# The end of a decoder layer on one core: last expert pair in its own code, and another order and split of the final normalisation

**Trace summary.** How to read it: one execution, slowest core, us unless ns; L and a number is a source line. 1 busy time by engine, 2 the same in 40 slices (tenths; PEclk the granted TensorE clock), 3 DMA queues, 4 the chain that set the end, 5 groups by cost and what they waited for, 6 DMA issues and landing times.

```text
span 2530.8 us, 33615 instructions
## 1 busy us (share of the span) xinstructions
PE 2364.9 (93%) x13472; PEld 2026.2 (80%) x13472; DVE 1693.1 (67%) x2654; ACT 1219.2 (48%) x1517; POOL 357.9 (14%) x261
## 2 busy tenths in 40 slices
PE   4999999999999999999999999999579999999974
PEld 3979888888888889999999988845268888888851
DVE  5269898898898884442233311167758888888869
ACT  2336767767767765431000000000147878787850
POOL 1200000000000000002343321100012222222210
PEclk8899999999999999999999999999779999999988
DMA  9382223223422325653111131121359999999954
GB/s 336 103 278 64 83 78 109 82 63 90 116 68 78 90 72 150 185 169 100 51 42 51 51 103 47 47 91 51 134 184 373 376 379 382 389 378 369 378 219 151
DMA packets 284750, 414.99 MB, mean 164 GB/s; under 512 B 18573, under 2 KB 207765, under 8 KB 281485
## 3 DMA queue, kind: packets, MB, share of 16 engines
q1 hardware_dynamic: 261618, 362.19, 42.4%
q0 software_dynamic: 14048, 34.39, 3.6%
q10 hardware_dynamic: 8928, 16.26, 2.2%
HBM read 382.08 MB, written 48.14 MB: 170 GB/s over the span
## 4 chain that ended last, share of the span: by engine, by line
PE 62%; DVE 28%; ACT 5%; issue 3%; DMA 2%; SPq 0%; ACTq 0%; POOLq 0%; POOL 0%; DVEq 0%
PE bank L2124 6%; PE bank L2126 6%; PE bank L2125 6%; PE bank L2359 5%; PE bank L2405 5%; PE bank L2407 5%; PE bank L2406 4%; PE bank L2291 4%; DVE arena L1514 4%; PE bank L2266 2%; PE bank L2268 2%; PE bank L2267 2%; DVE arena L1536 2%; PE bank L2423 2%; PE bank L2427 2%
## 5 line engine op out<-in xcount | busy, mean ns | idle before, releaser
L2124 PE MATMUL bank<-u_hi,w_pairs 128*128 128x344 f32 x1344 | 448.2, 333 | 1.4 <-DVE u_lo L1416 1.4
L2125 PE MATMUL bank<-u_lo,w_pairs 128*128 128x344 f32 x1344 | 431.7, 321 | 0.0
L2126 PE MATMUL bank<-u_hi,w_pairs 128*128 128x344 f32 x1344 | 431.5, 321 | 0.0
L1850 DVE TENSOR_TENSOR we_parts<-u_whole,we_parts 128x2048 fp32r<-128x2048 f32 x129 | 295.8, 2293 | 62.7 <-ACT we_parts L1246 61.4
L2124 PEld LDWEIGHTS bank<-u_hi,w_pairs 128*128 128x128 f32 x1344 | 255.9, 190 | 12.3 <-issue 10.5
L1246 ACT ACTIVATE we_parts<-u_whole 128x2048 fp32r<-128x2048 f32 x129 | 247.5, 1919 | 37.6 <-PE bank L2423 24.7
L2125 PEld LDWEIGHTS bank<-u_lo,w_pairs 128*128 128x128 f32 x1344 | 255.2, 190 | 3.8 <-issue 3.8
L2126 PEld LDWEIGHTS bank<-u_hi,w_pairs 128*128 128x128 f32 x1344 | 254.8, 190 | 0.0
L2405 PE MATMUL bank<-we_parts,x_parts 128*128 128x512 f32 x512 | 214.0, 418 | 3.7 <-DVE we_parts L1850 1.9
L2407 PE MATMUL bank<-we_parts,x_parts 128*128 128x512 f32 x512 | 202.0, 395 | 0.0
L2406 PE MATMUL bank<-we_parts,x_parts 128*128 128x512 f32 x512 | 201.2, 393 | 0.0
(11 more groups left out here) (378 smaller groups left out, 5281.6 us busy)
## 6 DMA issues: line engine op xcount, KB each, us to landing
u_whole<-in_w_moe_dram SPq DMA_DIRECT2D x128, 1024.0 KB, 7.9
arena<-in_w_moe_dram SPq DMA_DIRECT2D x64, 1024.0 KB, 7.8
arena<-in_w_in_dram SPq DMA_DIRECT2D x88, 512.0 KB, 6.6
arena<-in_w_ada_dram SPq DMA_DIRECT2D x24, 1024.0 KB, 7.2
arena<-in_w_ssm_out_dram SPq DMA_DIRECT2D x48, 512.0 KB, 4.0
arena<-cum_dram ACTq DMA_DIRECT2D x62, 256.0 KB, 3.3
yb_dram<-arena POOLq DMA_DIRECT2D x8, 1032.0 KB, 5.1
arena<-yb_dram SPq DMA_DIRECT2D x6, 1376.0 KB, 8.0
```

Source lines behind the costliest of these rows:

```text
L1850: dve.tensor_tensor(w_los[v], wraw[slot], w_his[v].bitcast(F32), ALU.subtract).then_inc(wlo_ready, 1)
L2124: pe.matmul(out, hi[:, k, :], u_hi[:, k, at], start=(k == 0), stop=False)
L2125: pe.matmul(out, hi[:, k, :], u_lo[:, k, at], start=False, stop=False)
L2126: last = pe.matmul(out, lo[:, k, :], u_hi[:, k, at], start=False, stop=(k == KD - 1))
```

**Timings so far.**

| | before |
|---|---|
| median of 3 runs | 2530.28 us (2529.82 to 2533.03) |
| the profiled execution: time, span | 2532.52 us, 2530.8 us |
| TensorE matmuls busy | 2364.9 us (93%) |
| VectorE busy | 1693.1 us (67%) |
| ScalarE busy | 1219.2 us (48%) |
| mean granted TensorE clock | 0.968 of full speed |

**Computes.**

```python
def _layernorm(x, g, b):
    mu = jnp.mean(xf, -1, keepdims=True)
    var = jnp.mean(jnp.square(xf - mu), -1, keepdims=True)
    return ((xf - mu) * lax.rsqrt(var + LN_EPS) * g + b)
...
    def expert_block(args):
        xblk, e = args
        gate, up = jnp.split(xblk @ w13[e], 2, axis=-1)
        return (jax.nn.silu(gate) * up) @ w2[e]
    yb = lax.map(expert_block, (xb, block_e)).reshape(-1, D)
    contrib = yb[dest] * sw[:, None]
    return jax.ops.segment_sum(contrib, stok, num_segments=T)
...
    f = _hier_moe(u2, ...)
    x = _layernorm(ALPHA * x + (1 + g2) * f, ln_ffn_g, ln_ffn_b)
```

**Change tried.** The last expert pair leaves the loop and has code of its own without the preparation of a following block; the loop runs one turn earlier. The last weights are split ahead of the last activation, and the copy of the last output goes half to ScalarE, half to VectorE. In the final part every tile has buffers of its own, so all loads are issued at once; the sample tile comes first and is summed by ScalarE and VectorE without TensorE. For each tile VectorE takes the row sum along with the residual add; ScalarE takes the squares about the mean, the root and the scaling `(z - mean) / std`; VectorE takes the reciprocal and multiplies by the gain and adds the offset. The steps of consecutive tiles are interleaved.

```diff
+        FIN_ORDER = [TILES] + list(range(TILES))
 @@ SyncE: loads and stores of the final part
-            for x in range(2):
-                sp.wait_ge(wlo_ready, extra * 12 + (12 * PAIRS - 7 + x))
-                sp.dma_start(wraw[x][:, 0:P], w13_v[:, 0, 0:P]).then_inc(wraw_landed[x], 16)
...
-            for i in range(3):
+            for i in FIN_ORDER:
                 load_rows(i)
-            for i in range(TILES + 1):
-                sp.wait_ge(y_out, i + 1)
+            for m, i in enumerate(FIN_ORDER):
+                sp.wait_ge(y_out, m + 1)
...
-                sp.dma_start(dst, fa[i % 3][0:rows, :]).then_inc(y_stored[i % 3], 16)
-                if i + 3 <= TILES:
-                    sp.wait_ge(y_stored[i % 3], 16 * (i // 3 + 1))
-                    load_rows(i + 3)
+                sp.dma_start(dst, fa[i][0:rows, :]).then_inc(y_stored, 16)
 @@ ScalarE
-            for i in range(PAIRS - 2):
+            for i in range(PAIRS - 3):
                 pair_turn(i)
             with act.Fori(0, extra + 1) as i:
-                pair_turn(i + (PAIRS - 2))
-            silu(1, extra * 2 + (2 * PAIRS - 1))
-            w_high(extra * 2 + (2 * PAIRS), 2)
-            h_high(1, extra * 2 + (2 * PAIRS - 1))
-            w_high(extra * 2 + (2 * PAIRS), 3, True)
-            out_rows(1, extra * 2 + (2 * PAIRS - 1), extra * 12 + (12 * PAIRS), extra * 16 + (16 * PAIRS))
-
-            for i in range(TILES + 1):
+                pair_turn(i + (PAIRS - 3))
+            end = extra * 2 + (2 * PAIRS)
+            expert_turn(0, end - 2, extra * 16 + (16 * PAIRS - 16))
+            expert_turn(1, end - 1, extra * 16 + (16 * PAIRS - 16), False)
+            for x in range(2):
+                act.wait_ge(wraw_landed[2 + x], extra * 32 + 32 * PAIRS)
+                act.wait_ge(wparts_used, extra * 12 + (12 * PAIRS - 4 + x))
+                act.activation(w_his[1 + x], wraw[2 + x], ACT.Copy).then_inc(whi_ready, 1)
+            silu(1, end - 1)
+            h_high(1, end - 1)
+            act.wait_ge(wparts_used, extra * 12 + 12 * PAIRS)
+            act.wait_ge(rows_stored[1], extra * 16 + (16 * PAIRS - 16))
+            act.activation(yo[1][:, 0:512], banks[4], ACT.Copy).then_inc(o_free, 1)
+
+            s = fst[0:NS, TILES]
+            act.wait_ge(tile_landed[TILES], 48)
+            act.activation(fa[TILES][0:NS, :], fa[TILES][0:NS, :], ACT.Copy,
+                           scale=wts[0:NS, TILES:TILES + 1]).then_inc(made_by_act, 1)
+            for m, i in enumerate(FIN_ORDER):
                 rows = P if i < TILES else NS
-                act.wait_ge(var_ready, 2 * TILES + 3 + i)
-                act.activation(mv2[0:rows, i % 2, 2:3], mv2[0:rows, i % 2, 1:2], ACT.Sqrt,
-                               bias=epsc[0:rows, :]).then_inc(std_ready, 1)
+                z, drop, s = fa[i][0:rows, :], fb[i][0:rows, :], fst[0:rows, i]
+                act.wait_ge(z_ready, m + 1)
+                st.did(act.activation(s[:, 1:2], s[:, 0:1], ACT.Copy, scale=-1.0 / D))
+                st.settle()
+                st.did(act.activation(drop, z, ACT.Square, bias=s[:, 1:2], accum_out=s[:, 2:3]))
+                st.settle()
+                act.activation(s[:, 3:4], s[:, 2:3], ACT.Sqrt, bias=epsc[0:rows, :],
+                               scale=1.0 / D).then_inc(std_ready, 1)
+                act.wait_ge(var_ready, 2 * TILES + 3 + m)
+                st.did(act.activation(s[:, 1:2], s[:, 1:2], ACT.Copy, scale=s[:, 2:3]))
+                st.settle()
+                act.activation(z, z, ACT.Identity, bias=s[:, 1:2], scale=s[:, 2:3]).then_inc(made_by_act, 1)
 @@ VectorE (the end; the last pair is peeled as on ScalarE)
+            for a in range(2):
+                last = dve.tensor_tensor(spread_f[a], widen(ident, 1, TILES), widen(wts[:, a * NI:a * NI + TILES], 2, P),
+                                         ALU.mult)
+            last.then_inc(spread_f_ready, 1)
+            for x in range(2):
+                dve.wait_ge(whi_ready, extra * 12 + (12 * PAIRS - 1 + x))
+                dve.tensor_tensor(w_los[1 + x], wraw[2 + x], w_his[1 + x].bitcast(F32),
+                                  ALU.subtract).then_inc(wlo_ready, 1)
+            h_both(1, end - 1)
+            h_low(1, end - 1)
...
+            dve.tensor_copy(yo[1][:, 512:1024], banks[5]).then_inc(o_free, 1)
+            def add_rows(m):
...
+                if i == TILES:
+                    dve.wait_ge(made_by_act, 1)
+                    fin.did(dve.scalar_tensor_tensor(z, fb[i][0:rows, :], wts[0:rows, NI + i:NI + i + 1], z, ALU.mult,
+                                                     ALU.add))
+                    fin.settle()
+                    fin.did(dve.tensor_tensor(z, z, g2_s, ALU.mult))
+                    fin.settle()
+                else:
+                    dve.wait_ge(f_summed, i + 1)
+                    dve.tensor_tensor(z, wide[i % 2][:, :], g2_p, ALU.mult).then_inc(f_scaled, 1)
+                    dve.wait_ge(f_scaled, i + 1)
+                dve.scalar_tensor_tensor(z, x1[0:rows, i, :], ALPHA, z, ALU.mult, ALU.add,
+                                         accum_out=s[0:rows, 0:1]).then_inc(z_ready, 1)
+            def finish(m):
...
+                dve.wait_ge(made_by_act, m + 2)
+                fin.did(dve.tensor_tensor(z, z, ffn_g[0:rows, :], ALU.mult))
                 fin.settle()
...
+                dve.tensor_tensor(z, z, ffn_b[0:rows, :], ALU.add).then_inc(y_out, 1)
+            def inverse(m):
...
+                dve.wait_ge(std_ready, 2 * TILES + 3 + m)
+                dve.reciprocal(s[:, 2:3], s[:, 3:4]).then_inc(var_ready, 1)
+            add_rows(0)
+            for m in range(TILES + 1):
+                if m:
+                    finish(m - 1)
+                inverse(m)
+                if m < TILES:
+                    add_rows(m + 1)
+            finish(TILES)
 @@ TensorE
-                turn_rows(1 - b, n + 1, 0, landed)
+                if landed is not None:
+                    turn_rows(1 - b, n + 1, 0, landed)
...
-            for i in range(TILES + 1):
-                rows = P if i < TILES else NS
-                pe.wait_ge(fin_landed[i % 3], 32 * (i // 3 + 1))
+            for i in range(TILES):
+                pe.wait_ge(tile_landed[i], 48)
                 if i >= 2:
                     pe.wait_ge(f_scaled, i - 1)
```

More of the change, by code:

```diff
@@ L143, in build @@
         K0 = ARENA - 3312
-        banks = [ctx.enter_context(nc.psum_tensor(f"bank{i}", [P, 512], F32)) for i in range(6)]
+        wide = [ctx.enter_context(nc.psum_tensor(f"bank{2 * i}{2 * i + 1}", [P, 1024], F32)) for i in range(3)]
+        banks = [wide[i // 2][:, 512 * (i % 2):512 * (i % 2) + 512] for i in range(6)]
         pair = ctx.enter_context(nc.psum_tensor("bank67", [P, 1024], F32))
@@ L198, in build @@
         mv2 = cum_t[:, 16:24].rearrange("p (x a) -> p x a", x=2)
+        fst = cum_t[:, 24:24 + 4 * (TILES + 1)].rearrange("p (x a) -> p x a", a=4)
         XR0 = K0 - (TILES + 1) * D
@@ L360, in build @@
         wraw = [u_whole[:, 0:2 * D], *w2_raw] + [u_whole[:, 2 * D * x:2 * D * x + 2 * D] for x in range(1, 4)]
-        fa = [u_whole[:, x * D:(x + 1) * D] for x in range(3)]
-        fb = [u_whole[:, x * D:(x + 1) * D] for x in range(3, 6)]
-        spread_f = arena[:, V2 + 4 * D:V2 + 4 * D + 2 * NI * P].rearrange("p (a t) -> p a t", t=P)
+        fa = [u_whole[:, x * D:(x + 1) * D] for x in range(TILES)] + [arena[:, S0 + 8 * D:S0 + 9 * D]]
+        fb = [arena[:, S0 + x * D:S0 + (x + 1) * D] for x in range(TILES)] + [arena[:, S0 + 9 * D:S0 + 10 * D]]
+        spread_f = [arena[:, 2 * D * a:2 * D * a + D].rearrange("p (i t) -> p i t", t=P) for a in range(2)]
+        FIN_ORDER = [TILES] + list(range(TILES))
         c_landed, small_landed = sem("c_landed"), sem("small_landed")
         wada_landed = [sem(f"wada_landed{i}") for i in range(4)]
-        x_landed = [sem(f"x_landed{i}") for i in range(4)]
+        tile_landed = [sem(f"tile_landed{i}") for i in range(TILES + 1)]
         consts_ready = sem("consts_ready")
@@ L383, in build @@
         cum_done, wend_ready = sem("cum_done"), sem("wend_ready")
-        spread_ready, spread_done, dt_ready = sem("spread_ready"), sem("spread_done"), sem("dt_ready")
+        dt_ready = sem("dt_ready")
         w_landed = [sem(f"w_landed{u}") for u in range(6)]
@@ L425, in build @@
         rows_stored = [sem(f"rows_stored{i}") for i in range(2)]
-        fin_landed = [sem(f"fin_landed{i}") for i in range(3)]
+        z_ready, made_by_act = sem("z_ready"), sem("made_by_act")
         u_hi_ready, u_lo_ready, split_ready = sem("u_hi_ready"), sem("u_lo_ready"), sem("split_ready")
@@ L429, in build @@
         f_scaled = sem("f_scaled")
-        y_stored = [sem(f"y_stored{i}") for i in range(3)]
+        y_stored = sem("y_stored")
         carried = sem("carried")
@@ L486, in load_x @@
                 src = t["x_prompt"][0, i * P:(i + 1) * P, :] if i < TILES else t["x_sample"].rearrange("b l d -> (b l) d")
```

(134 more changed lines are left out.)

**After the run.** New time over old: 0.9931, so faster.

The change takes 2514.32 us (median of 4 runs, 2512.48 to 2515.72) against 2531.66 us for the kernel before in the same runs (the three of the table above and a fourth, 2529.82 to 2533.76): ratio 0.9931, 95% interval 0.9915 to 0.9947.

The account below looks back on a forecast made before the run. VectorE was taken to bound the stretch after the last expert: from 2467 us, 8 x 5.1 + 2.5 + 1.7 = 45.0 us gives 2512.2, and the last store of 2.6 us and a little issue about 2515 us; range 2510 to 2523.

Parts of the forecast that it names:

- VectorE, not the loads, sets the old end: After the last expert: VectorE fills 61.2 us for nine tiles with almost no idle time; later loads alone would bring nothing.
- About 5.1 us of VectorE for a prompt tile: Final normalisation: 1.6 us per prompt tile leave VectorE; four passes of 1.2 to 1.3 us and a reciprocal stay.
- the forecast of 45.0 us for the stretch: Final part from 2467 us: 8 x 5.1 + 2.5 + 1.7 us, ending at 2512.2 us before the last store.
- ScalarE's 3.3 us a tile: Final part: two ScalarE passes of about 1.1 us and three small ones fit under VectorE's 5.1 us.
- where 1.7 was forecast: Last tile: ScalarE's last scaling, with nothing to hide it, adds 1.7 us.
- the sample tile moves into VectorE's wait ahead of 2467 us: Final part: of the 6.8 us turn for 8 sample rows, all but the last 2.5 us move in front.
- TensorE keeps ahead: Final part: TensorE, once awake, needs 3.7 us a tile and stays ahead of VectorE.
- The last expert pair in its own code: Last expert pair: dropped transposes and splits worth 1 us, weight splits now ahead of activation; zero, 1.5 us either way.
- The strongest way to the other side: Final loop: two ScalarE table loads of 1.28 us a tile lose 23 us, ending about 2538 us; slower given 0.05.

**Why the prediction was right, and where it was off.**

The main cause of the gain: from the first prompt tile's sum, 2467 us into the span, VectorE sets the end, and its stretch from there to its last pass fell from 61.2 us (2467.2 to 2528.4) to 43.1 us (2467.1 to 2510.2). The 18.1 us are made up of

- eight prompt tiles at 4.86 in place of 6.73 us (15.0),
- the sample tile's turn of 6.7 us, of which only the last two passes, 2.45 us, still lie in this stretch (4.3),
- 0.5 us of idle time that is gone,
- less 1.6 us of waiting for ScalarE's last scaling, which is new (each rounded).

The last store, now of 128 rows in place of 8, takes 0.6 us longer. That makes 17.5 of the 17.6 us between the two traces.

The runs agree, one part at a time. With the normalisation put back on VectorE and all else changed the kernel took 2525.09 us in place of 2514.32; the traces give 10.5 us for that part. What is left against the kernel before, 63.6 - 56.6 = 7.0 us by the traces, is the sample tile's move and small change. With the sample tile worked off last in place of first, and all else changed, the kernel took 2521.01 us. The run with the normalisation put back takes away ScalarE's share and the interleaving of tiles together; what each is worth alone was not run. That the first needs the second is argued, not shown: at the last tile, where nothing is interleaved, VectorE waits 1.64 us for ScalarE's scaling.

Point by point:

- The prediction held that VectorE, not the loads, sets the old end, so that loading every tile at once brings nothing by itself: right. With a pair of buffers for every tile, all loads issued at once and nothing else changed, the old kernel took 2530.45 against 2530.54 us.
- But the prediction stopped there, and that was a gap. The faster order needs those buffers. With three pairs of buffers under the new order of passes the kernel took 2541.57 us, slower than before the change, as VectorE waited 27.4 us for reloads. What was worth nothing by itself decides whether the rest is a gain.
- About 5.1 us of VectorE for a prompt tile were forecast: it is 4.86. The forecast adds up durations, which also come to 5.10 us in the trace, but several passes start about 0.07 us before the one ahead is recorded as ended. Over eight tiles this made the forecast of 45.0 us for the stretch 1.9 us too long.
- That ScalarE's 3.3 us a tile fit under VectorE's turn: right, 3.37 us. It waited for VectorE at each prompt tile, and behind 2467 us VectorE waited for it only at the last tile, 1.64 us, where 1.7 was forecast.
- That the sample tile moves into VectorE's wait ahead of 2467 us: right, and worth more than its passes. The first round on ScalarE, with the load of the root's table of 1.28 us, makes VectorE wait 3.15 us; with the sample tile first that wait is hidden behind TensorE's first sum, with the sample tile last it is not.
- That TensorE keeps ahead: right. After the first tile no VectorE pass waits for it, and the granted clock is 1.00 from 2467 to 2488 us.
- The last expert pair in its own code was counted as zero, 1.5 us either way: right within that. From the last matmuls of the second last block to those of the last it is 18.6 and 18.8 us in the two traces with the pair in the loop, and 17.6 to 18.2 us in the four with it in its own code, so 0.4 to 1.2 us less. In the total none of it is seen: VectorE starts on the first prompt tile at 2465.9 and 2467.2 us in the two traces and between 2465.9 and 2467.5 us in the four.
- The strongest way to the other side was two table loads a tile, as squares and root might need different tables: it did not happen. Copy, Square, Identity and Sqrt follow one another with a single load of 1283 ns in the whole final part. The Trainium skill, page "ScalarE: Activation LUTs", section "Table sets: the hidden batching unit", says that cheap functions (it names relu, copy, identity and abs) are in every set; the trace agrees for Copy and Identity. It shows the same here for Square, which ran ahead of that load and behind it.
- The predicted 2515 us against 2514.32 is closer than the terms deserve, and that part is luck. The sum was 1.9 us too long on VectorE. It also ran in the trace's span and gave it as the time, which in the profiled executions lies 1.7 (before) and 2.2 us (after) above the span. The two errors nearly cancel.

**What to carry to other kernels.**

First find which engine sets a stretch, then count only what leaves that engine there; a prefetch that the stretch does not wait for is worth nothing by itself. Count again with the new pace, though: a shorter turn and an interleaved order can make the same prefetch the condition for the whole gain. With three pairs of buffers, an order in which a tile's last passes stand behind the next tile's first ones put the reload into a loop with them. Work of 8 rows cost a full turn on VectorE here, so it belonged where that engine waited anyway, and a first round there also took a one-time cost, the table load, off the path.

**What the runs showed of the hardware.**

- A VectorE pass over 8 x 1024 took as long as over 128 x 1024 in the change: 1211 and 1225 ns for the same line.
- The row sum came almost free with the residual add: 1225 ns with it (in the change) and without it (before), and 82 ns for reading the accumulator. On ScalarE reading it took 186 ns behind the squares.
- A table load of 1.28 us on ScalarE was followed by the root 0.02 us later (2463.54 + 1.28, next start 2464.84); nothing more of its cost is to be seen.
- With three pairs of buffers, eight matmuls took 6.48 us after 10.8 us without matmuls (mean granted clock 0.52 in the six microseconds), 5.38 us after 9.4 and 6.48 us after 8.5; at the full clock they took 3.4 to 3.7 us.
